# A decoder layer on eight cores: every weight block brought in by two DMAs of 512 columns instead of one of 1024

**Profile.** One profiled execution on the slowest core, in us unless ns is written; L12 is line 12 of the kernel. 1 busy time (PEld: TensorE's weight loads), 2 busy tenths in 40 slices (PEclk: granted clock), 3 DMA queues, 4 the chain that ended last, 5 costly groups with the idle time before them and its releaser, 6 DMA issues.

```text
span 297.2 us, 8618 instructions; the slowest of 8 cores (291.5 to 297.2 us)
## 1 busy us (share of the span) xinstructions
PE 246.3 (83%) x3864; PEld 207.4 (70%) x3865; DVE 127.2 (43%) x290; ACT 89.7 (30%) x149; POOL 41.5 (14%) x21
## 2 busy tenths in 40 slices
PE   6999999979799899899989999577575858496990
PEld 2788888867577677676869666577575858486990
DVE  1439707586737846863773426110100110101225
ACT  3446210324725716453475002210100110101120
POOL 0759840000303023030200000000000000000000
PEclk9999999999999999979999999977979697979897
DMA  7999999985547445544552979999999999983001
GB/s 145 298 359 316 338 320 318 334 281 153 164 157 236 146 143 168 171 153 157 206 181 90 294 257 270 268 346 333 332 343 329 299 339 316 328 288 120 7 4 35
DMA packets 20172, 69.41 MB, mean 234 GB/s; under 512 B 2273, under 2 KB 2529, under 8 KB 20135
## 3 DMA queue, kind: packets, MB, share of 16 engines
q1 hardware_dynamic: 20135, 68.86, 72.2%
HBM read 68.58 MB, written 0.26 MB: 232 GB/s over the span
## 4 chain that ended last, share of the span: by engine, by line
PE 60%; DVE 13%; issue 11%; ACT 10%; DMA 2%; POOL 2%; SPq 0%; DVEq 0%; ACTq 0%
PE ps L689 60%; DVE sb_t L564 3%; DVE k_parts L534 3%; ACT k_parts L380 2%; DMA ring<-w_stream_in 2%; DVE sb_t L567 2%; DVE sb_z L542 2%; POOL ring_lo L320 2%; ACT sb_t L398 1%; ACT sb_t L396 1%; ACT sb_t L394 1%; ACT sb_t L400 1%; ACT w_hi L336 1%; DVE k_sums L494 0%; ACT k_sums L384 0%
## 5 line engine op out<-in xcount | busy, mean ns | idle before, releaser
L689 PE MATMUL ps<-x1T,ring 128*64 128x66 f32 (+1 forms) x1408 | 55.9, 245 | 19.0 <-issue 18.9
L689 PEld LDWEIGHTS ps<-x1T,ring 128*64 128x64 f32 x1408 | 53.8, 159 | 19.7 <-issue 19.7
L320 POOL TENSOR_TENSOR ring_lo<-ring,w_hi 128x1024 fp32r<-128x1024 f32 x16 | 40.0, 2511 | 101.5 <-ACT w_hi L336 94.1
L649 DVE SCALAR_TENSOR_TENSOR conv<-ps,col,conv 128x64 f32<-128x64 f32 x44 | 12.5, 284 | 84.0 <-ACT conv L424 83.3
L689 PE MATMUL ps<-aT,ring 128*64 128x64 f32 x704 | 29.2, 241 | 10.3 <-issue 9.7
L689 PEld LDWEIGHTS ps<-aT,ring 128*64 128x64 f32 x704 | 27.4, 156 | 10.8 <-issue 10.8
L424 ACT ACTIVATE conv<-ps,col 128x64 f32<-128x64 f32 x22 | 8.9, 404 | 72.6 <-PE ps L689 72.6
L689 PE MATMUL ps<-x_hi,w_hi 128*128 128x512 f32 x72 | 29.0, 402 | 1.1 <-POOL ring_lo L320 1.1
L689 PE MATMUL ps<-x_lo,w_hi 128*128 128x512 f32 x72 | 28.1, 391 | 0.0
L689 PEld LDWEIGHTS ps<-own,ring 128*64 128x64 f32 x768 | 24.9, 139 | 4.1 <-issue 3.8
L689 PE MATMUL ps<-own,ring 128*64 128x66 f32 x768 | 27.4, 225 | 0.1
(11 more groups left out here) (103 smaller groups left out, 273.1 us busy)
## 6 DMA issues: line engine op xcount, KB each, us to landing
ring<-w_stream_in SPq DMA_DIRECT2D x122, 512.0 KB, 9.6
x_raw<-xT_in SPq DMA_DIRECT2D x8, 256.0 KB, 9.8
ring<-w_stream_in SPq DMA_DIRECT2D x2, 256.0 KB, 4.4
vb_row<-rows_in SPq DMA_DIRECT2D x1, 512.0 KB, 9.3
ln_rows<-rows_in SPq DMA_DIRECT2D x2, 256.0 KB, 12.4
own<-x_own_in SPq DMA_DIRECT2D x1, 264.0 KB, 15.6
x_tokens<-x_rows_in SPq DMA_DIRECT2D x1, 264.0 KB
out_dram<-y SPq DMA_DIRECT2D x2, 128.0 KB, 2.3
```

The lines of the kernel that those rows point to most:

```text
L320: nc.gpsimd.tensor_tensor(ring_lo[:, n % RING, :], ring[:, n % RING, :], plain(w_hi[:, j % HI_SLOTS, :]), ALU.subtract).then_inc(lo_ready, 1)
L649: nc.vector.scalar_tensor_tensor(conv[:, j, :], bank(GATE_BANK + j)[:, tap:tap + MAIN], col[:, c:c + 1], conv[:, j, :], ALU.mult, ALU.add) ...
L689: return nc.tensor.matmul(out_, lhs, rhs, start=start, stop=stop, skip_group_check=True)
```

**Old kernel.**

| stretch of the slowest core (us from the span's start) | PE busy | granted clock | DMA share | GB/s |
|---|---|---|---|---|
| 30 to 60 (V, forget gate) | 30.00 of 30 | 1.00 | 1.00 | 328 |
| 60 to 165 (attention, projections) | 93.43 of 105 | 0.98 | 0.53 | 174 |
| 165 to 190 (W_out, first norm) | 24.78 of 25 | 1.00 | 0.93 | 264 |
| 210 to 230 (feed-forward) | 11.72 of 20 | 0.90 | 1.01 | 334 |
| 230 to 250 (feed-forward) | 14.84 of 20 | 0.76 | 1.00 | 312 |
| 270 to 290 (its end) | 17.59 of 20 | 0.91 | 0.03 | 7 |

**Task.**

```python
h = jnp.einsum('bsd,dn->bsn', x, w_in[l]) + b_in[l]
q_sb, k_sb, v_sb, q_fx, k_fx, v_fx, f_logit, g_sb, g_fx = jnp.split(h, SPLIT_POINTS, axis=-1)
o_sb = stick_breaking_attention(heads(q_sb), heads(k_sb), heads(v_sb))
cum_log_f = lax.cumsum(jax.nn.log_sigmoid(f_logit), axis=1)
o_fx = forgetting_attention(heads(q_fx), heads(k_fx), heads(v_fx), cum_log_f)
merged = jax.nn.sigmoid(g_sb) * (o_sb @ w_proj_sb) + jax.nn.sigmoid(g_fx) * (o_fx @ w_proj_fox)
x = layer_norm(DEEPNORM_ALPHA * x + merged @ w_out, ln1_g, ln1_b)
u_gate, u_val = jnp.split(x @ w_up, 2, axis=-1)
a = jax.nn.gelu(causal_depthwise_conv(u_gate, w_conv, b_conv), approximate=False) * u_val
x = layer_norm(DEEPNORM_ALPHA * x + a @ w_down, ln2_g, ln2_b)
```

**Change tried.** In `load`, each block from the second on is issued as two DMAs, columns 0 to 511 and 512 to 1023, both of which raise the slot's semaphore by 16. `arrived` waits for 32 per use of a slot instead of 16; slot 0 is short of 16, since the first half of block 0 raises another semaphore. A row of a block is 4096 bytes in DRAM and in SBUF; each of the new DMAs has 128 rows of 2048 bytes.

```diff
         def arrived(engine, n):
 
-            engine.wait_ge(raw_in[n % RING], 16 * (n // RING + 1))
+            engine.wait_ge(raw_in[n % RING], 32 * (n // RING + 1) - (16 if n % RING == 0 else 0))
...
                     used(sp, n - RING)
-                sp.dma_start(ring[:, n % RING, :], w_stream[n, :, :]).then_inc(raw_in[n % RING], 16)
+                for h in range(2):
+                    cs = slice(512 * h, 512 * (h + 1))
+                    sp.dma_start(ring[:, n % RING, cs], w_stream[n, :, cs]).then_inc(raw_in[n % RING], 16)
```

**Predicted.** Saturated weight loads ending near 270 us, with one block and the epilogue behind them, bound the kernel at about 280 us. Shorter TensorE waits taking off some 11 us of 18 gave 287.5 us, range 279.5 to 300.5 us.

**After the run.** Slower: a run takes 1.4% more time than it did.

The kernel became slower: 303.28 us (median of 4 runs, 301.03 to 304.29) against 298.73 us before (297.78 to 299.19), a ratio of 1.0137 with a 95% interval of 1.0077 to 1.0198.

A forecast was written before the change was run, and what follows sets the result against it.

The forecast's parts named there:

- The step that was right: Feed-forward part: TensorE's 28.5 us in 11 waits, each after 126 matmuls, are waits for next instructions queued behind weight packets.
- The step that failed: Feed-forward instruction fetches: halved packets shorten the queue ahead in time if its number stays; most of 28.5 us goes.
- The 11 us that it took off for shorter waits: Feed-forward part: expected gain from shorter TensorE waits, half to two thirds of the room, some 11 us of 18.
- a queue fixed in bytes: Queue ahead of an instruction fetch fixed in bytes: nothing changes, time stays near 298 us; chance 0.22 for within 0.5%.
- The rival that was underrated: Feed-forward part: 2048-byte packets less efficient or more packets queued ahead; 11 waits each grow 0.7 us, 306 us; chance 0.16.
- The floor of 280 us: Whole kernel: loads still end near 270 us; one block and 8 us of epilogue behind them give about 280 us.

**Why the prediction was wrong: with packets of half the size, twice as many stand ahead of an instruction fetch.**

**The forecast.** It said 287.5 us, faster, from a shorter wait of TensorE for instructions. Measured were 303.28 us after 298.73, slower by 1.4% (ratio 1.0137, interval 1.0077 to 1.0198).

**The main cause.** Most of the loss comes from the packets of 2048 bytes, which keep the DMA engines longer for the same bytes. (A packet of the trace is one row of a weight DMA. Each ratio is to the kernel before as measured beside that run, 298.01 or 298.2 us.) With them and one DMA for each block the kernel took 301.88 us, a ratio of 1.0119; with two DMAs for each block and packets of 4096 bytes (even and odd partitions) it took 298.58, a ratio of 1.0016; with packets of 1024 bytes and one DMA it took 303.39, a ratio of 1.0175. In the trace of the change, between 195 and 255 us, a weight packet kept its DMA engine 103.5 ns in the mean, two of them 207 against 200 for one of 4096 bytes. By the medians it is 2 x 84 = 168 ns against 159, so a second packet costs some 7 to 9 ns. At 1024 bytes four packets took 219 ns. The Trainium skill, "DMA: Bandwidth & Descriptors", "Why small descriptors are slow (HBM only)", names a fixed overhead for each packet besides its bytes; the trace agrees that there is one, with those 7 to 9 ns.

**How it reaches the end.** Not by weights that come late: with the change each feed-forward block landed at least 7.5 us ahead of its first matmul. The saturated stream was slower, 314.1 GB/s instead of 324.9 between 195 and 255 us, and it had fallen 1.5 blocks behind before 195 us already, so the last block landed at 275.9 us instead of 269.9. Up to that moment a block costs TensorE 1.77 us in both kernels, behind it 0.95 us, since its instruction fetches no longer meet a saturated queue. By then 52.4 blocks were done instead of 49.0. That is 3.4 x (1.77 - 0.95) = 2.8 us; the feed-forward part's end moved by 2.5 us and the mean span by 2.4. The sum is bookkeeping and no test, as the paces come from the same two profiled executions; what they show is that the paces hardly differ between the kernels. With packets of 1024 bytes it is 6.8 more blocks at 1.74 instead of 1.01 us, 4.9 us, where 4.4 us were measured.

**The step that was right.** TensorE's idle time after every 126 matmuls was read as a wait for its next instructions, queued behind weight packets. All 89 such waits before and all 96 after, counted over eight cores, ended 0.9 to 1.7 us behind the end of a packet of the instruction queue. With half the feed-forward rows not loaded and the same program, the waits fell from 28.8 to 16.5 us in the mean of the cores and the kernel took 280.56 us instead of 298.01.

**The step that failed.** The forecast said that packets of half the size make the queue ahead of a fetch shorter in time if their number stays. Their number doubled. The 11 us that it took off for shorter waits did not come: TensorE's waits were 28.8 us before and 29.9 us after. From a resume to the end of the next instruction packet it is 5.5 us before and 5.5 us after, and about 2.4 us once the weights have landed (mean of the 10 such waits of both traces). The 3.1 us between hold 16 packets of 4096 bytes (200 ns each) or 30 of 2048 (104 ns), 64 or 61 KB. With packets of 4096 bytes slowed to 272 ns, by DMAs of the lower or upper 64 partitions, that time grew to 7.0 us, which is 17 packets or 70 KB; with packets of 1024 bytes it was 5.2 us, 51 packets or 52 KB. So under a saturated stream it is roughly the bytes that stay the same, not the number and not the time. These are quotients of durations, estimates; no record shows the queue itself. The forecast had named this case, a queue fixed in bytes, and put the time near 298 us for it. That is right for the waits, and the slower packets come on top. The Trainium skill, "DMA: Bandwidth & Descriptors", "Queues, rings and completion order", says that an engine takes its queues in turn and drains a whole packet, of several descriptors, before it switches. That the fetches wait behind several rows of weights agrees with it. Its turns themselves no trace here shows. A turn of a fixed number of rows would have halved the 3.1 us, and they stayed.

**The rival that was underrated.** The forecast named less efficient 2048-byte packets as the way to a slower kernel and gave it 0.16, with every wait longer by 0.7 us and 306 us. The packets were less efficient, by 3.5% (207 ns against 200). The single wait did not grow; the number of waits did, from 89 to 96, with the time that the stream stays saturated, and a slower stream adds to the end only what it adds to that time. The floor of 280 us rested on loads that end near 270 us, and that end moved as well.

**What stays open.** The times lost 4.6 us and the two profiled executions differ by 2.0. Most of the gap is the choice of executions: the mean span of the eight cores was 294.3 us in the profiled execution before, where 21 other executions of that kernel had 292.8 in the mean (291.9 to 293.7), and 296.7 us in the profiled one after, where the four had 297.4. So the account above covers about half of the loss, and that the rest goes the same way is not shown. Of the 2.2 us that the feed-forward part grew by in these two traces, 1.1 us lie in the waits and 1.1 us between them, where the granted clock fell from 0.89 to 0.87.

Nor is every part of the loss the packets' alone. By the mean span the packets of 2048 bytes with one DMA cost 2.7 us, two DMAs with packets of 4096 bytes 1.4 us, and the change, with both, 4.6 us (less surely, as the kernel before took 298.73 us beside the change and 298.01 or 298.2 us beside the others). The stream shows the same: 321.8 GB/s, 329.3 and 314.1 where 324.9 was the rate before, so neither half of the change gives its rate alone. The run with one DMA also reads each half block as one run of DRAM, where the change reads 2048 bytes of every 4096; what the stride adds was not tried apart.

**What to carry to other kernels.**

Leave the rows of a saturated weight stream as long as they are: rows of half the length cost 1.2%, while twice the DMAs with rows of the same length didn't change the time of the slowest core (ratio 1.0016, interval 0.9976 to 1.0056). When TensorE stands idle at equal distances in instructions, hold the ends of its waits against the packets of the instruction queue before blaming the weights. Half the weight bytes shortened such waits here, from 28.8 to 16.5 us, and smaller packets didn't; fewer instructions were not tried. Charge a slower stream only with the blocks that it moves from the fast pace to the slow one.

**What the runs showed of the hardware.**

- Two DMAs of 64 rows each cost 10% (328.26 us) when one wrote partitions 0 to 63 and the other 64 to 127, and no time of the slowest core (298.58 us against 298.2) when they wrote the even and the odd ones; a packet took 272 and 197 ns. The Trainium skill, "SBUF — State Buffer", "Door 1: The DMA port swizzle (why `[64,N]` ≈ `[32,N]`)", says that partitions 0 to 63 reach 8 of the 16 ports through which DMAs write. The even partitions reach all 16 by its table, and these two times agree with that.
- A TensorE that runs float32 matmuls of 64 or 66 columns got through 126 of them in 3.9 us where the granted clock was 1.00 (5.75 us in a stretch where its mean was 0.63). Its next 16384 bytes of instructions had arrived 5.5 us after it resumed under a saturated weight stream, and about 2.4 us after it without one.
- Doubling the weight loads that SyncE issues, from 124 to 246, did not show in the time of the slowest core (298.58 us against 298.2).
